# Cached keys and values read two rows to a partition

## The diff under test

Each page is laid on half of the partitions: its row pair (2p, 2p+1) goes to one partition as 4 KB in one piece. An even page has partitions 0 to 63, the odd page after it partitions 64 to 127, and the two share the room of two columns of the group's buffer. Column n of the buffer then holds every other key of the two pages. Keys and values are laid in the same way. A page's transfer now overwrites what was two turned columns, so that its wait counts to the end of the pair.

```diff
         def page_free(sp, at, n):
             i, r = at // TURNS, at % TURNS
             if r < NG:
-                sp.wait_ge(s["ktp"], i * NPG + r * GP + n + 1)
+                sp.wait_ge(s["ktp"], i * NPG + r * GP + n // 2 * 2 + 2)
...
-                    sp.dma_start(dst[:, n, :], src[bass.ds(page * PAGE, PAGE), :]).then_inc(done, 16)
+                    half, pair = n % 2 * (P // 2), n // 2 * 2
+                    sp.dma_start(dst[half:half + P // 2, pair:pair + 2, :],
+                                 src[bass.ds(page * PAGE, PAGE), :].rearrange("(p two) c -> p two c", two=2)
+                                 ).then_inc(done, 16)
```

## The program it belongs to

```python
past_k = cache_k[l][page_table].reshape(bd, past, ATTN_HEADS, 2, QK_DIM)   # page_table (8, 32), pages of 128 keys
past_v = cache_v[l][page_table].reshape(bd, past, ATTN_HEADS, V_DIM)
...
def diff_attention(q, k, v, q_pos, k_pos, lam):
    s = jnp.einsum('bqhmd,bkhmd->bhmqk', q, k).astype(jnp.float32) * (QK_DIM ** -0.5)
    mask = k_pos[None, :] <= q_pos[:, None]
    p = jax.nn.softmax(jnp.where(mask, s, -jnp.inf), axis=-1)
    w = (p[:, :, 0] - lam * p[:, :, 1]).astype(v.dtype)
    return jnp.einsum('bhqk,bkhd->bqhd', w, v)
```

## The kernel as it stood

| | |
|---|---|
| time, median of 3 | 3617.83 us |
| the profiled execution's own time | 3609.88 us |
| its span | 3608.1 us |
| PE busy over the span | 3388.4 us (94%) |
| DVE busy | 2624.4 us (73%) |
| POOL busy | 2060.6 us (57%) |
| ACT busy | 841.4 us (23%) |
| read from and written to HBM | 972.05 MB, 48.77 MB |
| page transfers (512 of 256 KB) | from 670.9 to 1367.0 us |
| first instruction of the next block | 1495.3 us |

### One profiled run, no edit

One profiled execution on the slowest core, in us unless ns is written; L12 is line 12 of the kernel. 1 busy time (PEld: TensorE's weight loads), 2 busy tenths in 40 slices (PEclk: granted clock), 3 DMA queues, 4 the chain that ended last, 5 costly groups with the idle time before them and its releaser, 6 DMA issues.

```text
span 3608.1 us, 41350 instructions
## 1 busy us (share of the span) xinstructions
PE 3388.4 (94%) x12551; PEld 1756.8 (49%) x12551; DVE 2624.4 (73%) x5429; ACT 841.4 (23%) x1785; POOL 2060.6 (57%) x1636
## 2 busy tenths in 40 slices
PE   8999789899899987989999999999999999999898
PEld 5676464444444444744444444444444444444343
DVE  3344573377777776578888888887888788888884
ACT  2332560243434434411111111111111111111021
POOL 0000100058888888466777777777777677777540
PEclk9999899999999987999999999999999999999999
DMA  4100612478888885899999999999999999999961
GB/s 147 35 23 15 261 82 104 157 197 202 212 207 220 214 208 140 292 361 407 406 407 396 407 404 398 404 392 406 407 404 405 397 394 407 404 403 396 363 220 42
DMA packets 410615, 1023.34 MB, mean 284 GB/s; under 512 B 93965, under 2 KB 130030, under 8 KB 406834
## 3 DMA queue, kind: packets, MB, share of 16 engines
q0 software_dynamic: 221184, 604.27, 46.1%
q1 hardware_dynamic: 175138, 394.69, 31.4%
q10 hardware_dynamic: 14096, 22.02, 1.7%
HBM read 972.05 MB, written 48.77 MB: 283 GB/s over the span
## 4 chain that ended last, share of the span: by engine, by line
DMA 21%; POOL 18%; issue 8%; DVE 7%; PE 5%; ACT 0%; DVEq 0%; SPq 0%; ACTq 0%; POOLq 0%
DMA u<-in_peer_u,idx_all 20%; POOL v L2140 9%; POOL u L2132 9%; PE e_b L2065 2%; DVE u L2150 2%; DVE facc L2178 2%; PE e_b L2294 1%; PE e_b L2033 1%; DMA w_room<-x_scratch 1%; DVE k_room L2080 1%; PE e_b L2282 0%; DVE wq L2178 0%; DVE ln_st L970 0%; DVE w_room L2364 0%; DVE w_room L983 0%
## 5 line engine op out<-in xcount | busy, mean ns | idle before, releaser
L2132 POOL DMA_INDIRECT u<-in_peer_u,idx_all x576 | 723.3, 1256 | 402.3 <-DVE act L2150 259.2
L2065 PE MATMUL e_b<-w_room,e_room 128*128 128x512 f32 x2048 | 908.0, 596 | 24.1 <-DVE k_room L2080 14.9
L2150 DVE CUSTOM_DVE_ANT_0 u<-u,xb 128x1024 f32<-128x1024 f32 x576 | 705.9, 1226 | 296.6 <-DMA u<-in_peer_u,idx_all 288.8
L2033 PE MATMUL e_b<-wq 128*128 128x512 f32 x2048 | 900.4, 592 | 0.0
L2140 POOL DMA_INDIRECT v<-in_peer_v,idx_all x576 | 695.7, 1208 | 213.7 <-issue 176.4
L1762 POOL DMA_INDIRECT gate_scratch<-e_room,slot_of x384 | 606.3, 1579 | 200.5 <-issue 116.8
L2065 PEld LDWEIGHTS e_b<-w_room,e_room 128*128 128x128 f32 x2048 | 390.8, 191 | 521.9 <-issue 492.3
L2033 PEld LDWEIGHTS e_b<-wq 128*128 128x128 f32 x2048 | 379.5, 190 | 429.2 <-issue 429.2
L2178 DVE SCALAR_TENSOR_TENSOR facc<-v,w,facc 128x1024 f32<-128x1024 f32 x317 | 406.9, 1284 | 1.4
L2178 DVE SCALAR_TENSOR_TENSOR wq<-v,w,wq 128x1024 f32<-128x1024 f32 x254 | 326.1, 1284 | 0.5
L2026 ACT ACTIVATE wq<-e_b 128x512 f32<-128x512 f32 x256 | 138.9, 594 | 707.2 <-PE e_b L2019 707.2
(11 more groups left out here) (382 smaller groups left out, 3587.2 us busy)
## 6 DMA issues: line engine op xcount, KB each, us to landing
wq<-in_peer_u SPq DMA_DIRECT2D x128, 512.0 KB, 10.3
w_room<-in_peer_v SPq DMA_DIRECT2D x128, 512.0 KB, 10.5
w_room<-in_cache_k SPq DMA_DIRECT2D x192, 256.0 KB
w_room<-in_cache_v SPq DMA_DIRECT2D x160, 256.0 KB, 3.2
gate_scratch<-zeros SPq DMA_DIRECT2D x24, 1024.0 KB, 27.0
u<-in_cache_v SPq DMA_DIRECT2D x96, 256.0 KB
wq<-gate_scratch SPq DMA_DIRECT2D x96, 256.0 KB, 16.7
u<-in_cache_k SPq DMA_DIRECT2D x64, 256.0 KB
```

The source lines that it names most:

```text
L2033: last = pe.matmul(AQ[c % 2][:, 0:DT], UT[c % 2][:, k, :], x1Td[:, k, :], start=(k == 0), stop=(k == KC - 1))
L2065: last = pe.matmul(OQ[i % 2][b][:], WT[n % 2][:, c, m * P:m * P + P], Vd[(4 * n + c) % NVD][:, b * 512:b * 512 + 512], start=(c == 0), sto ...
L2132: pool.indirect_dma_start(u[x % NU], None, a["peer_u"], bass.IndirectOffsetOnAxis(ap=idx_all[:, t, h, j:j + 1], axis=0)).then_inc(s_u[x % ...
L2150: dve.tensor_tensor_reduce(u[x % NU], u[x % NU], xb[t % 2][:], 1.0, 0.0, ALU.mult, ALU.add, act16[k % 2][:, j:j + 1]).then_inc(s["ufree"], 1)
```

## A guess before measuring

TensorE was taken to bound the page-reading stage, with little DMA time on the path. 3617.8 us less about 7 us of waits for keys gave 3611 us, 8 times in 10 between 3598 and 3623.

## On the chip

Change in run time: +0.69%.

After the change the kernel takes 3641.92 us (median of 4 runs, 3640.56 to 3645.01), before it 3617.73 us in the same comparison: a ratio of 1.0069, 95% interval 1.0053 to 1.0085. It is slower by some 24 us. The profiled execution has a span of 3639.8 us, against 3608.1 us before; these two stand 31.7 us apart, more than the medians, as the profiled execution of before took 3609.88 us, less than the median of its kernel.

What follows compares the result with a forecast made beforehand.

Steps and rivals of the forecast that it cites:

- rows of 4 KB should take some of the DMA time away: In the page-reading stage, narrow packets cost DMA time (199 GB/s against 412 with wide rows); wider rows should save some.
- the change can give back at most 13.4 us: In the whole page-reading stage TensorE stands still for cached keys 13.4 us in ten waits, so gain at most 0.37%.
- the pages land somewhat sooner: Half the bound, about 7 us, is won; page numbers are still read and transfers still issued one by one.
- The strongest way to the other side: SyncE's 38 waits for turned pages each grow about 0.55 us, all reaching TensorE: 21 us added, 3639 us; held unlikely.
- some 14 us can be taken before GpSimd's scatter sets the end: At the block's end the last scatter ends at 1476.0 us, TensorE's last matmul at 1489.7 us, leaving that room.

## Looking back

### Why the prediction was wrong

**Main cause.** The prediction named 3611 us, a gain of 7; the kernel took 3641.92 us. The change is slower mainly because of SyncE, which issues the transfers. It paces the keys: per page it reads a page number and issues one transfer, 1.10 us in all before the change. A transfer to 64 partitions takes it 477 ns to issue where one to 128 took 333 ns, so the interval grew to 1.25 us and the 32 key pages of a sequence take 40.2 us in place of 35.4 us. With the old layout and three idle instructions added per page, which give the same pace, the kernel took 3634.31 us, 0.65% (0.41 to 0.88%) over before: the loss of the change is 0.69%. With every other partition in place of half of them the transfers cost nearly what they did before the change (54.3 us of an engine per MB; before 53.2, changed kernel 59.3) and the issue stayed long; the loss stayed too, 0.77% (0.48 to 1.06%). In the traces of all three kernels TensorE's idle time up to the next block is 112.6 to 113.0 us, against 97.0 before. The rest of the delay in the traces is longer busy time of TensorE for the same work: 15.4 us in the changed kernel and 10.4 us with the slower issue alone, both at a granted clock of 0.90 in place of 0.92, and 0.7 us with every other partition, at 0.91. It goes with the clock; why the clock fell is not shown.

**That rows of 4 KB should take some of the DMA time away: wrong in sign.** The prediction read the low rate of the stage, 199 GB/s against 412 GB/s elsewhere, as the cost of narrow packets; but the 412 GB/s are those of a store of zeros to memory, another kind of transfer. The packets were halved and a mean one took twice as long, so that a MB held the engines for 59.3 us in place of 53.2. On every other partition the same 4 KB packets cost 54.3 us, as the old rows did when issued as slowly, so it is the neighbouring half that makes them dear, and the longer row gains nothing here. The Trainium skill, "SBUF — State Buffer", section "Door 1: The DMA port swizzle", says that partitions 0 to 63 reach only 8 of the 16 ports that a transfer to all 128 reaches. The times per MB agree with it in direction: 59.3 us on a neighbouring half, 53.2 us on all 128 partitions; that the ports are the reason here was not shown.

**That the change can give back at most 13.4 us, TensorE's waits for keys: not contradicted as a bound, and not what decided.** With the page numbers made constants, so that SyncE is far ahead, the old layout took 3603.61 us, 0.27% (0.14 to 0.41%) faster than before. TensorE ended the block 11.4 us sooner there.

**That the pages land somewhat sooner, with their transfers issued one by one as before: the step that failed.** The gain of 7 us rested on it. It saw that the issue was serial and took its price as unchanged, where the price rose from 333 to 477 ns a page and the keys of a sequence came to be issued 4.8 us later. Both numbers stood in the trace of before: SyncE's interval of 1.10 us filled the stretch of the keys, and stores of 64 rows took 477 to 536 ns beside 326 to 347 ns for stores of 128 rows.

**The strongest way to the other side was the wait until both pages of a pair are turned, 21 us: the size was near by chance, the mechanism wrong.** With this wait alone in the old kernel the time was 3611.82 us, a ratio of 1.0003 (0.9986 to 1.002).

**That some 14 us can be taken before GpSimd's scatter sets the end in place of TensorE: near, but the scatter's own end moves too.** With constant page numbers in the old layout TensorE ended 11.4 us sooner and the scatter 3.4 us later, at 1479.4 us, which was then the end. With constant page numbers in the new layout the DMA engines were full, the scatter ended at 1515.4 us in place of 1476.0, and the kernel took 3632.45 us. So behind the issue stands a second cost: with the page number read for even pages alone and used twice, which brings the issue back to the old pace (34.4 us for the keys of a sequence), the new transfers still lose 0.41% (0.24 to 0.59%). The two don't add up: the changed kernel loses hardly more than the slower issue alone, and its transfers, issued more slowly, cost less per MB (59.3 us in place of 67.4 at the old pace). How much of the 24 us the transfers claim in the changed kernel stays open, as the times with every other partition spread from 3629 to 3652 us; the run at the old pace also read each page that it used twice.

### What to carry to other kernels

Where one queue issues hundreds of transfers in a row, its interval from issue to issue is a stage of its own: compare it with the rate at which the data are used before giving it work or taking some away. A transfer's price has an issuing side that doesn't follow its bytes (here 256 KB took 333 ns to issue in one shape and 477 ns in another); look in the trace for another transfer of the new shape and read what its issue took. A wider row wasn't a cheaper transfer here, where it came with a narrower set of partitions; compare the engines' time per MB, not the packets.

### What the runs showed of the hardware

A transfer of 64 rows took SyncE longer to issue than one of 128 rows of the same width: 477 and 492 ns against 326 and 332 ns for stores of 4 KB rows, 536 ns against 347 ns for stores of 2 KB rows. A page laid on half of the partitions took 477 ns, on every other partition 483 ns, on all of them 333 ns. Why is not shown.

The same 4 KB packets cost the DMA engines 59.3 us per MB into a neighbouring half of the partitions and 54.3 us on every other partition, at the same pace of issue (the keys of a sequence in 40.2 and 40.3 us). Issued faster, with constant page numbers, the neighbouring half went up to 69.2 us, with the engines busy all the time, while 2 KB rows on all partitions went from 53.2 to 49.6 us.

One cost hid behind the other: with the long issue of the changed kernel the scatter ended at 1486.3 us, 34.7 us before TensorE, and with its issue sped up (the page numbers as constants) it ended at 1515.4 us, after TensorE, and the loss only fell from 0.69% to 0.56%.
